# A streaming encoder step: the first microseconds reordered, with part of the squares moved to GpSimd

## The chip, the cores and the metric

The kernel runs on one core of one Trainium2 chip. The metric is the device time of one execution in microseconds (us). Three timed runs of the kernel before gave 1856.88, 1857.33 and 1860.25 us; the median, 1857.33 us, is the number to compare with.

## The reference, cut to what matters

Two layers of an encoder trunk are computed for 512 prompt frames and 32 decode frames, which the kernel handles together as 544 columns. All that the change touches is the very start of the first layer:

```python
xn = rmsnorm(x, g_mix)        # y = x * rsqrt(mean(x*x) + EPS) * g
(q_a, k_a, v_a, q_m, k_m, v_m, o_m, i_m, f_m, b_c, c_c, h_c) = jnp.split(xn @ w_in, offs, axis=-1)
ig = i_m + gb[0]
lf = log_sigmoid(f_m + gb[1])  # then a running sum and a running maximum over the frames of each chunk of 64
```

`i_m` and `f_m` are four columns each: the gates of the mLSTM, whose running sums and maxima are taken before its scores can be made.

## The kernel before

**Layout.** Features lie on the 128 partitions, frames on the free axis. `xT` holds x as 8 rows of k (k is the block of 128 input features), each 128 x 544. Every projection is a sum over k on TensorE. Products are made in split precision: an operand is cut into a high part (`xn_hi`, `w_hi`, made by ScalarE) and a low part (`xn_lo`, `w_lo`, made by VectorE as the difference), and each k takes six matmuls of 128 x 272 columns (two halves of the frames; low weight by high x, high weight by low x, high by high). These six are called a row step here.

**Weight units.** Weights come in units of 128 x 1024 (512 KB), numbered in the order of use: unit 0 holds the gates, units 1 and 2 the first two mLSTM query tiles (`ml` 0 and 1, result `mq`), 3 and 4 the key tiles (`mk`), and so on. `raw` has three buffers for them, `w_hi` and `w_lo` three. Their split is done one unit ahead of use: at the first step of unit n, ScalarE and VectorE split unit n+1 (line 991 and line 1184). In the opening loop only unit 0 is split (lines 973 and 1160).

**Normalisation.** The projections run on x times g, without the inverse root. The root is applied when a result leaves its bank. ScalarE squares the rows of x (line 970), VectorE adds them into `ssum` (line 1168), step `norm_sum` makes TensorE sum over the partitions (lines 527 and 528), VectorE takes the inverse root (lines 533 to 537), step `norm` makes TensorE spread it over all partitions (lines 779 and 786), and ScalarE copies it to `rstd` (lines 1033 and 1035).

**Order.** `build_layer` writes one list of steps, which every engine walks in that order, doing its own part of each; all engines are in order, and semaphores tie them. The opening list is: gates row steps 0 to 2, `norm_sum`, gates 3 to 5, `norm`, gates 6 and 7, then the `ml` tiles. The results land in two pairs of banks (`proj`, a pair by the parity of the tile), and a pair has to be read out before the tile after the next may start.

**The rows chain.** The read-out of the gates (lines 1208 to 1214, `gst`) ends in the semaphore `biased`. It starts eight small transfers on SyncE's queue that turn the gates into `rows`, 36 x 64. Step `rows_scan` 0 stands behind `ml` 1: VectorE waits for these transfers, starts log-sigmoid (line 1342, then ScalarE, then line 1345) and a scan of twelve small instructions (lines 1292 and 1293). Only then does it split unit 4, which TensorE needs for the first `mk` row step after `ml` 2.

## Time and profile before

| | |
|---|---|
| median of three runs | 1857.33 us |
| the profiled execution itself | 1860.14 us |
| its span in the trace | 1858.4 us |
| TensorE busy | 1797.5 us, 97% |
| VectorE busy | 943.7 us, 51% |
| ScalarE busy | 575.1 us, 31% |
| GpSimd busy | 0.4 us, 6 instructions |
| first matmul | 11.54 us into the span |

TensorE is busy nearly all the time, so the time can fall only where it stands still or runs at its lower clock. A busy matmul is not one at full speed: the page counts it as busy at either clock. The waits of the opening are read from the views that follow.

### The profile page before, as it was taken

The numbers are of one execution on the slowest core, as the hardware profiler recorded it, in microseconds if no ns is written. First come the engines' busy times: TensorE is split into PE (matmuls) and PEld (weight loads), VectorE is DVE, ScalarE is ACT, GpSimd is POOL, SyncE is SP. The second block draws the span as 40 slices with busy tenths as digits, with TensorE's granted clock in tenths as the row PEclk, the third lists the DMA queues.
The fourth block names the chain that finished last, engine by engine and source line by source line (L and its number), as shares of the span: only waits on it lengthen the run. The fifth ranks groups of instructions, "written<-read, shape, count | busy, mean of one in ns | idle before, by whom it ended". The sixth has DMA issues, their size and how long they took to land.

```text
span 1858.4 us, 33823 instructions
## 1 busy us (share of the span) xinstructions
PE 1797.5 (97%) x14460; PEld 1717.3 (92%) x14460; DVE 943.7 (51%) x2116; ACT 575.1 (31%) x1018; POOL 0.4 (0%) x6
## 2 busy tenths in 40 slices
PE   6999999999999999999999899999999999999996
PEld 6989888998899999999999798899889999999996
DVE  4674667544454434434565557755444443343344
ACT  4311445323432212212332124542333322122222
POOL 0000000000000000000000000000000000000000
PEclk9999999999999999999999999999999999999998
DMA  5213424323222222222322342242231222222232
GB/s 196 80 47 72 81 71 131 103 80 97 89 81 83 93 89 87 96 80 92 110 88 69 47 77 83 81 140 77 92 120 59 79 92 91 91 86 93 85 92 82
DMA packets 55692, 166.29 MB, mean 89 GB/s; under 512 B 10616, under 2 KB 13432, under 8 KB 55288
## 3 DMA queue, kind: packets, MB, share of 16 engines
q1 hardware_dynamic: 55544, 164.14, 29.2%
q8 instruction: 115, 1.88, 0.4%
q14 instruction: 33, 0.27, 0.1%
HBM read 152.92 MB, written 11.15 MB: 88 GB/s over the span
## 4 chain that ended last, share of the span: by engine, by line
PE 91%; DVE 6%; issue 2%; ACT 1%; DMA 0%; DVEq 0%; SPq 0%; ACTq 0%
PE proj L747 25%; PE proj L749 24%; PE proj L750 24%; PE work L935 2%; PE work L922 2%; PE work L951 2%; PE work L899 1%; PE work L786 1%; PE proj L737 1%; DVE w_lo L1184 1%; PE proj L738 1%; PE proj L739 1%; PE work L527 1%; PE work L808 1%; PE proj L742 1%
## 5 line engine op out<-in xcount | busy, mean ns | idle before, releaser
L750 PE MATMUL proj<-xg_hi,w_hi 128*128 128x272 f32 x1664 | 446.3, 287 | 0.0
L749 PE MATMUL proj<-xg_lo,w_hi 128*128 128x272 f32 x1664 | 446.0, 287 | 0.0
L1184 DVE TENSOR_TENSOR w_lo<-raw,w_hi 128x1024 fp32r<-128x1024 f32 (+1 forms) x269 | 324.3, 1206 | 125.7 <-ACT w_hi L991 125.0
L749 PE MATMUL proj<-xn_lo,w_hi 128*128 128x272 f32 x1376 | 376.0, 291 | 0.0
L750 PE MATMUL proj<-xn_hi,w_hi 128*128 128x272 f32 x1376 | 375.2, 291 | 0.0
L747 PE MATMUL proj<-xg_hi,w_lo 128*128 128x272 f32 x1664 | 347.0, 290 | 0.0
L991 ACT ACTIVATE w_hi<-raw 128x1024 fp32r<-128x1024 f32 (+1 forms) x269 | 277.9, 1036 | 170.4 <-PE proj L750 170.1
L749 PEld LDWEIGHTS proj<-xg_lo,w_hi 128*128 128x128 f32 x1664 | 313.4, 188 | 0.0
L750 PEld LDWEIGHTS proj<-xg_hi,w_hi 128*128 128x128 f32 x1664 | 313.2, 188 | 0.0
L747 PE MATMUL proj<-xn_hi,w_lo 128*128 128x272 f32 x1376 | 297.7, 298 | 14.2 <-DVE w_lo L1160 11.5
L749 PEld LDWEIGHTS proj<-xn_lo,w_hi 128*128 128x128 f32 x1376 | 264.1, 192 | 0.0
L750 PEld LDWEIGHTS proj<-xn_hi,w_hi 128*128 128x128 f32 x1376 | 263.5, 192 | 0.0
L747 PEld LDWEIGHTS proj<-xg_hi,w_lo 128*128 128x128 f32 x1664 | 259.5, 188 | 0.4
L747 PEld LDWEIGHTS proj<-xn_hi,w_lo 128*128 128x128 f32 x1376 | 218.9, 192 | 21.1 <-DVE w_lo L1160 11.5
L749 PE MATMUL proj<-hid_lo,w_hi 128*128 128x272 f32 x704 | 189.8, 289 | 0.0
L750 PE MATMUL proj<-hid_hi,w_hi 128*128 128x272 f32 x704 | 189.1, 286 | 0.0
L1266 DVE TENSOR_TENSOR xT<-xT,proj 128x272 f32<-128x272 f32 x160 | 62.8, 434 | 233.4 <-PE proj L750 233.4
L747 PE MATMUL proj<-hid_hi,w_lo 128*128 128x272 f32 x704 | 144.3, 286 | 0.0
L749 PEld LDWEIGHTS proj<-hid_lo,w_hi 128*128 128x128 f32 x704 | 132.3, 188 | 0.0
L750 PEld LDWEIGHTS proj<-hid_hi,w_hi 128*128 128x128 f32 x704 | 132.0, 187 | 0.0
L747 PEld LDWEIGHTS proj<-hid_hi,w_lo 128*128 128x128 f32 x704 | 109.7, 188 | 0.0
L1016 ACT ACTIVATE hid_hi<-hid 128x544 fp32r<-128x544 f32 x44 | 29.0, 660 | 222.9 <-DVE hid L1275 222.9
(265 smaller groups left out, 1859.4 us busy)
## 6 DMA issues: line engine op xcount, KB each, us to landing
raw<-in_weights SPq DMA_DIRECT2D x270, 512.0 KB, 3.5
xT<-in_x SPq DMA_DIRECT2D x4, 544.0 KB, 6.4
out_k_fm<-kh SPq DMA_DIRECT2D x8, 272.0 KB, 3.8
out_y_fm<-y SPq DMA_DIRECT2D x8, 272.0 KB, 2.6
out_p_att_v<-vtok_a SPq DMA_DIRECT2D x8, 256.0 KB, 2.0
out_mk_fm<-mkT SPq DMA_DIRECT2D x8, 256.0 KB, 4.1
xkT<-in_mem_kT SPq DMA_DIRECT2D x8, 256.0 KB, 3.2
xv<-in_mem_v SPq DMA_DIRECT2D x8, 256.0 KB, 3.8
```

The costliest lines, as they stand in the source:

```text
L527: nc.tensor.matmul(bank[:, n * t:n * t + n], x[:, P * t:P * t + P], columns, start=True, stop=True)
L737: mm(o, xl[:, c], wh, start=first, stop=False)
L747: mm(pb[h][:, 0:HALF], wl, xh[:, a:b], start=first, stop=False)
L749: mm(pb[h][:, 0:HALF], wh, xl[:, a:b], start=False, stop=False)
L750: last = mm(pb[h][:, 0:HALF], wh, xh[:, a:b], start=False, stop=final)
L922: last = mm(wk[3][:, 0:m], v, aT[0:kk, job(j) % 2, m * t:m * t + m], start=(t == 0), stop=(t == nt - 1))
L935: last = mm(wk[job(j) % 2][0:m, 0:N_MEM], qc[:, r, d, q0:q0 + m], mkT[:, 2 * h + d, :] if i < NQ else xkT[:, r, d, :], start=(d == 0), sto ...
L951: last = mm(wk[3][:, 0:SEQ], mv[:, t, c:c + P], pT[:, r, t, 0:SEQ], start=(t == 0), stop=(t == 1))
L991: af(w_hi[:, n % NHL, 0:nt, :], raw[:, n % RAW, 0:nt, :], ACT.Copy).then_inc(split_hi, 1)
L1016: af(hid_hi[:, j % HID, :], hid[:, j % 2, :], ACT.Copy).then_inc(S.hid_hi_s, 1)
L1184: v.tensor_tensor(w_lo[:, s, 0:nt, :], raw[:, r, 0:nt, :], w_hi[:, s, 0:nt, :].bitcast(F32), ALU.subtract).then_inc(split_lo, 1)
L1266: v.tensor_tensor(xT[:, j, a:b], xT[:, j, a:b], proj[s][h][:, 0:HALF], ALU.add).then_inc(slot_free[s], 1)
```

## The change

Only layer 0's opening changes, in these points:

- SyncE's queue: x rows 0 and 1, unit 0, x rows 2 and 3, unit 1, then the rest of x, the constants, unit 2. `mem` and `bias` go behind units 3 and 5.
- ScalarE: a copy of one column (`warm`) ahead of the first wait for x. Squares of rows 0, 1, 3, 5, 7 only. Units 0, 1 and 2 are split behind rows 0, 3 and 7.
- GpSimd squares rows 2, 4 and 6 and adds them up, five instructions on 128 x 544, each waiting for the one before. VectorE adds their sum to `ssum` last.
- TensorE: gates 0, `ml` 0 row 0, gates 1, `ml` 0 row 1, and so on to row 3, then gates 4 to 7, `norm_sum`, `ml` 0 rows 4 to 7, `ml` 1 rows 0 to 3, `norm`, `ml` 1 rows 4 to 7.
- The gates are copied out of their banks by ScalarE without `rstd`, right behind their last row step (`gates_out`), and VectorE multiplies the copies (4 x 544) once `rstd` is there. Steps `evac` 0 and 1, behind `norm`, do that and the read-out of `ml` 0. The eight transfers of `rows` hang on `evac` 0.

```diff
+SPLIT_AT = (0, 3, 7)
+SQ_ACT, SQ_POOL = (0, 1, 3, 5, 7), (2, 4, 6)
...
     gates = tile("gates", 0)
-    steps.extend([gates[0], ("norm_sum", 0), gates[1], ("norm", 0), gates[2]])
+    if l == 0:
+        tile("ml", 0)
+        g, m = ([("unit", (n, k, k + 1)) for k in range(KT)] for n in range(2))
+        early.update((0, 1))
+        held.update((0, 1))
+        for k in range(KT):
+            steps.extend([g[k], m[k]] if k < KT // 2 else [g[k]])
+        third = tile("ml", 1)
+        steps.extend([("gates_out", 0), ("norm_sum", 0), *m[KT // 2:], third[0], ("norm", 0), ("evac", 0), ("evac", 1), third[1]])
+    else:
+        steps.extend([gates[0], ("norm_sum", 0), gates[1], ("norm", 0), gates[2]])
 
     rows = [("params", 0), ("rows_scan", 0), ("rows_scan", 1), ("rows_last", 0), ("rows_carry", 0), ("rows_turn", 0), ("lam", 0), None]
     for n, ((kind, j), step) in enumerate(zip([("ml", n) for n in range(6)] + [("o", 0), ("o", 1)], rows)):
-        steps.extend(tile(kind, j))
+        if l or n > 1:
+            steps.extend(tile(kind, j))
...
                 load(g_first[:], dram["g_first"], p_g)
-                load(xT[:, 0:2, :], dram["x"][:, 0:2, :], p_x[0])
-                load(raw[:, 0], dram["weights"][0].rearrange("p (k c) -> p k c", c=P), raw_in[0])
-                for c in range(1, KT // 2):
+                for c in range(KT // 2):
                     load(xT[:, 2 * c:2 * c + 2, :], dram["x"][:, 2 * c:2 * c + 2, :], p_x[c])
+                    if c < 2:
+                        load(raw[:, c], dram["weights"][c].rearrange("p (k c) -> p k c", c=P), raw_in[c])
                 load(const[:], dram["consts"], p_c)
+                load(raw[:, 2], dram["weights"][2].rearrange("p (k c) -> p k c", c=P), raw_in[2])
                 load(par[:], dram["params"], p_par)
-                for n in range(1, RAW):
-                    load(raw[:, n], dram["weights"][n].rearrange("p (k c) -> p k c", c=P), raw_in[n])
-                load(m_in[:], dram["mem"], p_m)
-                load(bias[:], dram["bias"], p_bias)
...
+                    def spread_rows():
+                        sp.wait_ge(S.biased, 1)
+                        for q in range(2):
+                            for h in range(H_M):
+                                load(rows[h * NC_M:(h + 1) * NC_M, q, :],
+                                     gst[h:h + 1, q, :].rearrange("o (c t) -> o c t", c=NC_M), S.rows_spread)
...
                             if n == 0 and a == 0:
                                 for k in range(LA):
                                     weights(RAW + k)
+                                load(m_in[:], dram["mem"], p_m)
                             if a == 0:
                                 weights(n + LA + RAW)
+                            if (n, a) == (1, 0):
+                                load(bias[:], dram["bias"], p_bias)
...
+                        elif (kind, j) == ("evac", 0):
+                            spread_rows()
...
-                                pe.wait_ge(p_add, KT - 1)
+                                pe.wait_ge(p_add, len(SQ_ACT))
...
+                act.wait_ge(p_set, 1)
+                af(warm[:], one_t[:], ACT.Copy)
                 act.wait_ge(p_g, 16)
                 for k in range(KT):
                     if k % 2 == 0:
                         act.wait_ge(p_x[k // 2], 16)
-                    if k >= 3:
-                        act.wait_ge(p_add, k - 2)
                     af(xn_hi[:, k, :], xT[:, k, :], ACT.Copy, scale=g_first[:, k:k + 1]).then_inc(p_xh, 1)
-                    af(sq[:, k % 2, :] if k else ssum[:], xT[:, k, :], ACT.Square).then_inc(p_sq, 1)
-                    if k == 1:
-                        act.wait_ge(raw_in[0], 16)
-                        af(w_hi[:, 0], raw[:, 0], ACT.Copy).then_inc(split_hi, 1)
+                    if k in SQ_ACT:
+                        n = SQ_ACT.index(k)
+                        if n >= 3:
+                            act.wait_ge(p_add, n - 2)
+                        af(sq[:, n % 2, :] if n else ssum[:], xT[:, k, :], ACT.Square).then_inc(p_sq, 1)
+                    if k in SPLIT_AT:
+                        n = SPLIT_AT.index(k)
+                        act.wait_ge(raw_in[n], 16)
+                        af(w_hi[:, n], raw[:, n], ACT.Copy).then_inc(split_hi, 1)
...
-                            if b == units[n]["nk"]:
+                            if b == units[n]["nk"] and n not in PLAN.held:
                                 evacuate(n)
                         elif kind == "hi":
                             split(j)
+                        elif kind == "gates_out":
+                            act.wait_ge(unit_done, 1)
+                            for h, (a, b) in enumerate(HALVES):
+                                af(gst[:, 0, a:b], proj[0][h][0:H_M, 0:HALF], ACT.Copy)
+                                af(gst[:, 1, a:b], proj[0][h][32:32 + H_M, 0:HALF], ACT.Copy).then_inc(slot_free[0], 1)
...
-                    if k == 2:
-                        dve.wait_ge(split_hi, 1)
-                        v.tensor_tensor(w_lo[:, 0], raw[:, 0], w_hi[:, 0].bitcast(F32), ALU.subtract).then_inc(split_lo, 1)
                     dve.wait_ge(p_xh, k + 1)
                     v.scalar_tensor_tensor(out=xn_lo[:, k, :], in0=xT[:, k, :], scalar=g_first[:, k:k + 1],
                                            in1=xn_hi[:, k, :].bitcast(F32), op0=ALU.mult, op1=ALU.subtract).then_inc(p_xl, 1)
-                    if k:
-                        dve.wait_ge(p_sq, k + 1)
-                        if k >= 2:
-                            dve.wait_ge(p_add, k - 1)
-                        v.tensor_tensor(ssum[:], ssum[:], sq[:, k % 2, :], ALU.add).then_inc(p_add, 1)
+                    if k in SPLIT_AT:
+                        n = SPLIT_AT.index(k)
+                        dve.wait_ge(split_hi, n + 1)
+                        v.tensor_tensor(w_lo[:, n], raw[:, n], w_hi[:, n].bitcast(F32), ALU.subtract).then_inc(split_lo, 1)
+                    n = SQ_ACT.index(k) if k in SQ_ACT else 0
+                    if n:
+                        dve.wait_ge(p_sq, n + 1)
+                        if n >= 2:
+                            dve.wait_ge(p_add, n - 1)
+                        v.tensor_tensor(ssum[:], ssum[:], sq[:, n % 2, :], ALU.add).then_inc(p_add, 1)
+                dve.wait_ge(p_pool, 2 * len(SQ_POOL) - 1)
+                dve.wait_ge(p_add, len(SQ_ACT) - 1)
+                v.tensor_tensor(ssum[:], ssum[:], oc[:, 0, :], ALU.add).then_inc(p_add, 1)
...
+                            if l == 0:
+                                tile_read(dve, l, "gates", 0)
+                                v.tensor_tensor(gst[:, 0, 0:T], gst[:, 0, 0:T], rstd[0:H_M, :], ALU.mult)
+                                settle(v.tensor_tensor(gst[:, 1, 0:T], gst[:, 1, 0:T], rstd[0:H_M, :], ALU.mult))
...
+                        elif kind == "evac":
+                            evacuate(j)
...
+                done = 0
+                for n, k in enumerate(SQ_POOL):
+                    pool.wait_ge(p_x[k // 2], 16)
+                    nc.gpsimd.tensor_tensor(oc[:, min(n, 1), :], xT[:, k, :], xT[:, k, :], ALU.mult).then_inc(p_pool, 1)
+                    done += 1
+                    pool.wait_ge(p_pool, done)
+                    if n:
+                        nc.gpsimd.tensor_tensor(oc[:, 0, :], oc[:, 0, :], oc[:, 1, :], ALU.add).then_inc(p_pool, 1)
+                        done += 1
+                        pool.wait_ge(p_pool, done)```

**VectorE, the start of the opening.** `xn_lo` is a low part of x, `w_lo` of a weight unit, `ssum` the sum of squares. Before:

```order
L1162 SCALAR_TENSOR_TENSOR xn_lo<-xT,g_first,xn_hi 128x544 [waits p_xh,p_g]
L1162 SCALAR_TENSOR_TENSOR xn_lo<-xT,g_first,xn_hi 128x544 [waits p_xh]
L1168 TENSOR_TENSOR ssum<-ssum,sq 128x544 [waits p_sq]
L1160 TENSOR_TENSOR w_lo<-raw,w_hi 128x1024 [waits split_hi]
L1162 SCALAR_TENSOR_TENSOR xn_lo<-xT,g_first,xn_hi 128x544 [waits p_xh]
L1168 TENSOR_TENSOR ssum<-ssum,sq 128x544 [waits p_add,p_sq]
```

The same place now:

```order
L1187 SCALAR_TENSOR_TENSOR xn_lo<-xT,g_first,xn_hi 128x544 [waits p_xh,p_g]
L1192 TENSOR_TENSOR w_lo<-raw,w_hi 128x1024 [waits split_hi]
L1187 SCALAR_TENSOR_TENSOR xn_lo<-xT,g_first,xn_hi 128x544 [waits p_xh]
L1198 TENSOR_TENSOR ssum<-ssum,sq 128x544 [waits p_sq]
L1187 SCALAR_TENSOR_TENSOR xn_lo<-xT,g_first,xn_hi 128x544 [waits p_xh] x2
L1192 TENSOR_TENSOR w_lo<-raw,w_hi 128x1024 [waits split_hi]
```

The first low weight moves ahead of row 1, and a second one stands behind row 3.

**TensorE, around `norm`.** `work<-const,root` spreads the inverse root over the partitions. Before, it stands ahead of gates row 6:

```order
L749 MATMUL proj<-xn_lo,w_hi 128x272
L750 MATMUL proj<-xn_hi,w_hi 128x272
L779 MATMUL work<-const,root 128x32 [waits root_ready_0,p_c,free2]
L786 MATMUL work<-const,root 128x128 x4
L747 MATMUL proj<-xn_hi,w_lo 128x272 [waits p_xl]
```

Now it stands between rows 3 and 4 of `ml` 1:

```order
L767 MATMUL proj<-xn_lo,w_hi 128x272
L768 MATMUL proj<-xn_hi,w_hi 128x272
L797 MATMUL work<-const,root 128x32 [waits root_ready_0,p_c,free2]
L804 MATMUL work<-const,root 128x128 x4
L765 MATMUL proj<-xn_hi,w_lo 128x272 x2
```

There were six row steps ahead of it, and there are twenty now.

**VectorE, from the root to the wait for `rows`.** Before:

```order
L1213 TENSOR_SCALAR gst<-gst,par 4x544 [waits p_par,slot_free0]
L1214 TENSOR_SCALAR gst<-gst,par 4x544
L1184 TENSOR_TENSOR w_lo<-raw,w_hi 128x1024 [waits split_hi]
L1198 TENSOR_TENSOR mq<-proj,rstd 128x272 [waits unit_done]
L1198 TENSOR_TENSOR mq<-proj,rstd 128x272
L1184 TENSOR_TENSOR w_lo<-raw,w_hi 128x1024 [waits split_hi]
L1198 TENSOR_TENSOR mq<-proj,rstd 128x272 [waits unit_done]
L1198 TENSOR_TENSOR mq<-proj,rstd 128x272
L1342 SCALAR_TENSOR_TENSOR rows<-rows 36x64 [waits rows_spread_0]
```

Now:

```order
L1217 TENSOR_TENSOR w_lo<-raw,w_hi 128x1024 [waits split_hi]
L1242 TENSOR_TENSOR gst<-gst,rstd 4x544 [waits unit_done,slot_free0,free3,free2]
L1243 TENSOR_TENSOR gst<-gst,rstd 4x544
L1251 TENSOR_SCALAR gst<-gst,par 4x544 [waits p_par,own_dve]
L1252 TENSOR_SCALAR gst<-gst,par 4x544
L1231 TENSOR_TENSOR mq<-proj,rstd 128x272 [waits unit_done]
L1231 TENSOR_TENSOR mq<-proj,rstd 128x272
L1231 TENSOR_TENSOR mq<-proj,rstd 128x272 [waits unit_done]
L1231 TENSOR_TENSOR mq<-proj,rstd 128x272
L1382 SCALAR_TENSOR_TENSOR rows<-rows 36x64 [waits rows_spread_0]
```

Between the last `gst` instruction, which starts the eight transfers, and the wait for them stood one weight split, the read-out of `ml` 0, another split and the read-out of `ml` 1; only the two read-outs stand there now. The split of unit 4 still comes behind the scan that follows the last row shown.

## Rows read from the trace of the kernel before

**Rows 1.** The page, busy time of each engine, share, instructions.

```profile
PE 1797.5 (97%) x14460; PEld 1717.3 (92%) x14460; DVE 943.7 (51%) x2116; ACT 575.1 (31%) x1018; POOL 0.4 (0%) x6
```

**Rows 2.** Who TensorE waited for until 120 us: total, times, longest.

```profile
PE proj L747 <- DVE w_lo L1160: 11.5, 1, 11.5
PE work L527 <- DVE ssum L1168: 3.6, 1, 3.6
...
PE proj L747 <- DVE w_lo L1184: 0.3, 1, 0.3
```

**Rows 3.** Stretches: length, busy time (instructions) by engine, granted clock, DMA share, GB/s.

```profile
28.00:36.00 8.00, 8.00 (x67) 8.00 (x66) 3.96 (x8) 2.60 (x3) 0.00 (x0) 1.00 0.02 4
...
39.00:39.50 0.50, 0.50 (x7) 0.50 (x6) 0.00 (x0) 0.00 (x0) 0.00 (x0) 1.00 0.04 5
...
147.20:150.60 3.40, 1.56 (x18) 1.50 (x18) 3.37 (x2) 0.00 (x0) 0.00 (x0) 1.00 0.53 33
150.60:154.00 3.40, 3.40 (x18) 3.40 (x16) 0.02 (x1) 0.00 (x0) 0.00 (x0) 0.50 0.61 99
```

**Rows 4.** Timeline of ScalarE and VectorE, 0 to 19 us: start, duration, instruction.

```profile
5.50 1.28 ACT L969 ACT_TABLE_LOAD   x1 [5.50 <-DMA xT<-in_x]
...
6.80 0.75 ACT L969 ACTIVATE xn_hi<-xT,g_first 128x544 fp32r<-128x544 f32 x1
7.45 0.64 ACT L970 ACTIVATE ssum<-xT 128x544 f32<-128x544 f32 x1
...
8.00 0.73 ACT L969 ACTIVATE xn_hi<-xT,g_first 128x544 fp32r<-128x544 f32 x1
...
9.18 1.04 ACT L973 ACTIVATE w_hi<-raw 128x1024 fp32r<-128x1024 f32 x1
...
10.26 1.23 DVE L1160 TENSOR_TENSOR w_lo<-raw,w_hi 128x1024 fp32r<-128x1024 f32 x1
...
18.75 0.72 DVE L1168 TENSOR_TENSOR ssum<-ssum,sq 128x544 f32<-128x544 f32 x1
```

**Rows 5.** The four transfers of x, from issue to landing.

```profile
DMA to landing us min/median/max: 4.2/6.4/7.7
```

**Rows 6.** Timeline of TensorE, 23 to 30 us.

```profile
23.10 0.66 PE L747 MATMUL proj<-xn_hi,w_lo 128*128 128x272 f32 x2
...
24.46 0.66 PE L747 MATMUL proj<-xn_hi,w_lo 128*128 128x272 f32 x2
...
25.96 0.63 PE L779 MATMUL work<-const,root 32*128 32x32 f32 x2
...
28.82 0.41 PE L747 MATMUL proj<-xn_hi,w_lo 128*128 128x272 f32 x2
...
29.57 0.42 PE L747 MATMUL proj<-xn_hi,w_lo 128*128 128x272 f32 x2
```

**Rows 7.** Timeline of TensorE, layer 1's `norm_sum` and `norm`.

```profile
931.06 1.02 PE L527 MATMUL work<-ones,ssum 128*128 128x1 f32 x8 [0.67 <-DVE ssum L1333]
...
935.27 0.38 PE L779 MATMUL work<-const,root 32*128 32x32 f32 x2 [0.59 <-DVE root L537]
...
936.49 0.49 PE L747 MATMUL proj<-xn_hi,w_lo 128*128 128x272 f32 x2
```

**Rows 8.** Timeline of ScalarE, VectorE and SyncE's queue, 28 to 48 us.

```profile
28.26 0.60 ACT L1035 ACTIVATE rstd<-work 128x512 f32<-128x512 f32 x1 [1.44 <-PE work L786]
...
32.10 0.48 DVE L1214 TENSOR_SCALAR gst<-gst,par 4x544 f32<-4x544 f32 x1
...
32.62 6.04 SPq L565 DMA_DIRECT2D rows<-gst  x8
...
41.82 0.79 DVE L1198 TENSOR_TENSOR mq<-proj,rstd 128x272 f32<-128x272 f32 x2 [4.11 <-PE proj L750]
42.53 0.21 DVE L1342 SCALAR_TENSOR_TENSOR rows<-rows 36x64 f32<-36x64 f32 x1
...
46.85 1.23 DVE L1184 TENSOR_TENSOR w_lo<-raw,w_hi 128x1024 fp32r<-128x1024 f32 x1
```

More of the change, by code:

```diff
@@ L90, in lay_bias, with build_layer @@
     return out
-def build_layer(l, units, tiles, early):
+def build_layer(l, units, tiles, early, held):
     steps = []
@@ L269, in __init__ @@
     def __init__(self):
-        self.units, self.tiles, self.early = [], [], set()
-        self.steps = [build_layer(l, self.units, self.tiles, self.early) for l in range(DEPTH)]
+        self.units, self.tiles, self.early, self.held = [], [], set(), set()
+        self.steps = [build_layer(l, self.units, self.tiles, self.early, self.held) for l in range(DEPTH)]
         self.layer_units = [1 + max(u for m, _, _, u in self.tiles if m == l) for l in range(DEPTH)]
@@ L362, in hybrid_streaming_encoder_step @@
         one_t = sb("one_t", [P, 1])
+        warm = sb("warm", [P, 1])
         u_out = sb("u_out", [P, 2, 2, 2])
@@ L463, in hybrid_streaming_encoder_step @@
         p_x = [sem(f"p_x{c}") for c in range(KT // 2)]
-        y_done, e_out = sem("y_done"), sem("e_out")
+        y_done, e_out, p_pool = sem("y_done"), sem("e_out"), sem("p_pool")
         class Signals:
@@ L625, in _ @@
                                 load_memory(1)
-                            if u["kind"] == "gates":
-                                sp.wait_ge(S.biased, 1)
-                                for q in range(2):
-                                    for h in range(H_M):
-                                        load(rows[h * NC_M:(h + 1) * NC_M, q, :],
-                                             gst[h:h + 1, q, :].rearrange("o (c t) -> o c t", c=NC_M), S.rows_spread)
+                            if u["kind"] == "gates" and l:
+                                spread_rows()
                             if u["kind"] == "b" and u["j"] == 1:
@@ L1206, in evacuate @@
                         if kind == "gates":
[L1207 to L1211 removed]
+                            if l == 0:
+                                tile_read(dve, l, "gates", 0)
+                                v.tensor_tensor(gst[:, 0, 0:T], gst[:, 0, 0:T], rstd[0:H_M, :], ALU.mult)
+                                settle(v.tensor_tensor(gst[:, 1, 0:T], gst[:, 1, 0:T], rstd[0:H_M, :], ALU.mult))
+                            else:
+                                for h, (a, b) in enumerate(HALVES):
+                                    v.tensor_tensor(gst[:, 0, a:b], proj[s][h][0:H_M, 0:HALF], rstd[0:H_M, a:b], ALU.mult)
+                                    v.tensor_tensor(gst[:, 1, a:b], proj[s][h][32:32 + H_M, 0:HALF], rstd[32:32 + H_M, a:b],
+                                                    ALU.mult).then_inc(slot_free[s], 1)
+                                tile_read(dve, l, "gates", 0)
                             dve.wait_ge(p_par, 16)
@@ L1299, in _ @@
                                 split(n + LA)
-                            if b == units[n]["nk"]:
+                            if b == units[n]["nk"] and n not in PLAN.held:
                                 evacuate(n)
+                        elif kind == "evac":
+                            evacuate(j)
                         elif kind == "lo":
@@ L1540, in _ @@
                 nc.gpsimd.memset(ones[:], 1.0).then_inc(p_set, 1)
+                done = 0
[7 more added lines that the diff above has]
+                        done += 1
+                        pool.wait_ge(p_pool, done)
 def kernel(**inputs):
```

6 lines of the change are left out of this document (1 added, 5 removed).

## The prediction, written before the changed kernel ran

> **What bounds the kernel now.** I read the page first: TensorE is busy 97% of the span [rows 1], so a change of a few microseconds at the start counts only if TensorE's whole stream comes earlier. Then the waits of TensorE until 120 us [rows 2]: 11.5 us for the first low weight, 3.6 us for the sum of squares, and 0.3 us for a later `w_lo`. The last is small and matters most. It is the wait ahead of `ml` tile 3 (unit 4), and it says that at 48.1 us VectorE's chain and TensorE arrive together: any gain of TensorE before that point is kept only if the chain comes earlier too. Then the pace: a row step of six matmuls takes 24.46 - 23.10 = 1.36 us early on and 29.57 - 28.82 = 0.75 us from 28 us on [rows 6]. The first is TensorE at 1.2 GHz, the second at 2.4 GHz; the three row steps ahead of `norm` (25.96) began about 21.8 us, so the dense stream took some 6.2 us to the faster pace. At 147 us the granted clock fell after a stretch with TensorE busy 1.56 of 3.40 us and was back 3.4 us later [rows 3]. Last, the timeline of the rows chain [rows 8].
>
> **The start.** ScalarE's table load (1.28 us) waits for x before; now the `warm` copy draws it ahead. The first `xn_hi` starts at 5.5 instead of 6.80 [rows 4]. Steps on ScalarE, by the starts of its neighbours [rows 4]: `xn_hi` 0.65, a square 0.55, a `w_hi` 1.0. Row 0 with its square ends at 6.7. The last x now lands at about 3.1 + 7.7 = 10.8 us [rows 5], at some 544 KB in 1.3 us; unit 0 lands at about 6.7, unit 1 at 9.3, both in time. `w_hi` 0 runs 6.9 to 7.9; rows 1, 2, 3 with two squares take 3 x 0.65 + 2 x 0.55 = 3.05; `w_hi` 1 runs 10.95 to 12.0; `w_lo` 1 adds 1.23 [rows 4]. TensorE does gates row 0 at 9.3 (before 11.54), then stands until 13.3 and is fed from there on. VectorE's end of `ssum`: it has five `ssum` adds instead of seven but two more weight splits of 1.23, so it ends near 19.7 against 18.75 + 0.72 = 19.5 [rows 4]. TensorE no longer waits for it, since eleven row steps now stand ahead of `norm_sum`.
>
> **TensorE to the end of `ml` 1.** From 13.3 I let the low clock last 4.8 us, the middle between the two spans seen, 3.4 and 6.2 [rows 3, 6]. In it 4.8 / 1.36 = 3.5 row steps pass; the other 7.5 to `norm_sum` take 5.7 us: 23.8. `norm_sum` 1.1 [rows 7], eight row steps 6.0, so `norm` starts at 30.9; `norm` 1.2 [rows 7], four more row steps 3.0: `ml` 1 is done at 35.1. Before, its read-out began at 41.82 [rows 8], so TensorE is 6.4 us ahead.
>
> **The rows chain.** `norm` started at 25.96 before [rows 6] and starts at 30.9 now, five microseconds later, because twenty row steps stand ahead of it instead of six. It ends at 32.1; ScalarE's copy to `rstd` takes 0.60 [rows 8] and I allow 0.3 for its start: 33.0. Two multiplications of 4 x 544 (0.65 from start to start, as an add on 544 columns) and two additions (0.45 each) bring `biased` to 35.4; before it was 32.10 + 0.48 = 32.6 [rows 8]. Copying the gates out unscaled frees a bank that nobody waited for, and saves 0.4 us of the gates' read-out at most. Then the eight transfers: their issue takes 6.04 us and starts with `biased` [rows 8]; the last of their bytes moved around 39.3 us [rows 3], so they land 7.2 us behind `biased`, at 39.8 before. There they were hidden, since VectorE came to line 1342 at 42.53 [rows 8]. Now they land at 42.6, and VectorE, done with both read-outs at about 37, stands in front of them. Queued behind this wait on VectorE are the scan and then the split of unit 4, which ended at 46.85 + 1.23 = 48.1, that is 5.6 us behind line 1342 [rows 8]. So unit 4 is split at 48.2. TensorE starts `ml` 2 at 36.2 (it needs the bank of `ml` 0, whose read-out now stands behind the gates; 1.1 us of standing), ends it at 42.2 and waits 6.0 us. Net at this point: +0.1 us. The whole 6.4 us go into a new wait of 1.1 and 6.0.
>
> **The restart.** TensorE's stream there ran at 2.4 GHz before [rows 3]. After 6.0 us of standing it will be at 1.2 GHz, as after the 147 us stretch, which had less idle time. For 3.4 to 6.2 us each 1.36 us do the work of 0.75, a loss of 1.5 to 2.8; I take 2.1.
>
> **GpSimd beside VectorE.** GpSimd has only six tiny instructions in this trace [rows 1], so neither its speed nor what it does to VectorE is seen. Its five instructions run from about 8 us (x rows 2 and 3), in the stretch where VectorE makes `w_lo` 1. Low end: nothing, they run beside it. High end: VectorE stands still through each of the five. The nearest row is VectorE's own instruction on 128 x 544, 0.72 us [rows 4]; at twice that, 1.44, five are 7.2 us, less the 0.8 that VectorE has spare before `w_lo` 1: 6.4. All of it would pass into `w_lo` 1, `norm`, `biased` and unit 4. I take three instructions at 0.72, 2.2 us, since three have their operands before `w_lo` 1 is due. The low end is kept as an own case.
>
> On this the Trainium skill (SBUF — State Buffer, "Who interferes with whom") says that a VectorE instruction with two SBUF inputs contends with a GpSimd one that reads SBUF, and that the later one to issue stands still until the other is done. All the opening's VectorE instructions have two such inputs. By its GPSIMD Engine Reference ("Elementwise — side-by-side cycle accounting"), 4497 ns for 2048 columns, one of 544 would be an estimated 1.2 us and five 6.0. No run here shows either yet; by these two pages the high end would hold.
>
> **The sum.** On the profiled execution's own time: 1860.14 + 0.1 + 2.1 + 2.2 = 1864.5 us. That execution (span 1858.4) is 2.8 us over the median 1857.33, so in terms of the median: 1861.7 us, +4.4. By this kernel's own runs (1856.88 to 1860.25) about 0.2%, 3.7 us, is what a measurement can tell from no change.
>
> **The rivals.** (1) *GpSimd costs VectorE nothing.* The forecast without its third term: 1859.5. With the first clock rise early or late (+-0.7) and the restart 1.5 to 2.8, 1858 to 1861: no change that can be told. For it: nothing here shows a collision. (2) *Full collision.* 6.4 instead of 2.2: 1865.9. For it: GpSimd and VectorE both have work from 8 to 19 us, and each GpSimd instruction that asks while VectorE is busy would be next. Against it: GpSimd waits for x and for itself, so not every one can stand in the way. (3) *The gain is kept, faster than before.* Place: line 1342 and the split of unit 4. TensorE is 6.4 us ahead at the end of `ml` 1 and loses 1.1 at the bank; if unit 4 were split by 42.2, 5.3 us would remain: 1852.0. It needs `rows` by 36.6, that is 6 us earlier; it decides from 5 us earlier, where the wait gets too short for the clock to fall; each microsecond in between gives back one. Against it: the issue of the eight transfers alone takes 6.04 us [rows 8], and the order has `norm` behind twenty row steps. For it: only my positions of `norm` and of the clock's rise are computed; all durations are from rows. (4) *The change doesn't do what it says*: if unit 1 or x came late, the dense stream would begin after 13.3; it is a part of case 2's side, +1 to +3.
>
> **Chances.** Forecast (GpSimd costs 1 to 4 us) 0.42; rival 1 0.28; rivals 2 and 4 0.18; rival 3 and what lies between it and no change 0.12. Faster by over 0.2%: rival 3, 0.12. Slower by over 0.2% (from 1861.05): rivals 2 and 4 whole, 0.18; of the forecast five sixths, 0.35: 0.53. Within: 0.35. The forecast's own range is 1860 to 1864. The range with 8 in 10 takes in rival 1 and the most of rival 2, and on the low side part of the way to rival 3: 1855 to 1867.5.
>
> **What would show it.** In the changed kernel's waits TensorE's longest after the first is one for `w_lo` of line 1217 of about 6 us, ending between 47 and 52; its 3.6 us for `ssum` is gone. VectorE's wait at line 1382 is 5 us or more and is ended by a DMA. The granted clock shows 0.50 for a stretch in the wait or right behind it. First matmul at 9.3, dense stream from 13.3 (without collision) or up to 20 (with all of it); if `w_lo` takes more than 1.23 us or starts long after its `w_hi`, it is GpSimd. `biased` comes at 35 or later against 32.6. I am wrong if TensorE passes from `ml` 2 to `ml` 3 without a wait, or if `rows` lands before 40 us.

## The result and the profile after

Four runs of the changed kernel gave 1865.3 to 1872.99 us, median 1867.1; the kernel before had 1857.11 beside them (four runs). The ratio is 1.0057, 95% interval 1.0041 to 1.0073: slower, by 10.0 us between the medians where I had forecast 4.4. The profiled executions differ by less: 1865.3 against 1860.14, +5.2, and my sum for it was 1864.5. The profiled execution after was the fastest of its four, the one before was slower than its median.

The page after, busy time and waits of TensorE to 120 us (in total, times, longest):

```profile
PE 1798.6 (97%) x14460; PEld 1717.8 (92%) x14460; DVE 946.7 (51%) x2112; ACT 574.3 (31%) x1020; POOL 8.9 (0%) x11
```

```profile
PE proj L765 <- DVE w_lo L1192: 14.7, 2, 8.9
PE proj L765 <- DVE w_lo L1217: 5.7, 1, 5.7
PE proj L765 <- DVE mq L1231: 0.8, 1, 0.8
PE work L826 <- issue: 0.8, 1, 0.8
```

Against [rows 1] TensorE's busy time grew by 1.1 us, though its work is the same. Against [rows 2] the 3.6 us for `ssum` are gone, the first wait is split in two (8.9 and 5.8, with one row step between), and the 0.3 us ahead of unit 4 became 5.7: the wait that the forecast put there at 6.0.

VectorE and GpSimd at the start, then the rows chain and the first step of `ml` 3 (start, duration, instruction, idle time before it in brackets), one fence for each stretch and engine:

```profile
7.60 1.22 DVE L1192 TENSOR_TENSOR w_lo<-raw,w_hi 128x1024 fp32r<-128x1024 f32 x1 [0.66 <-ACT w_hi L996]
8.74 1.61 DVE L1187 SCALAR_TENSOR_TENSOR xn_lo<-xT,g_first,xn_hi 128x544 fp32r<-128x544 f32 x1
10.28 0.71 DVE L1198 TENSOR_TENSOR ssum<-ssum,sq 128x544 f32<-128x544 f32 x1
10.92 3.39 DVE L1187 SCALAR_TENSOR_TENSOR xn_lo<-xT,g_first,xn_hi 128x544 fp32r<-128x544 f32 x2
14.23 2.11 DVE L1192 TENSOR_TENSOR w_lo<-raw,w_hi 128x1024 fp32r<-128x1024 f32 x1
16.26 1.86 DVE L1198 TENSOR_TENSOR ssum<-ssum,sq 128x544 f32<-128x544 f32 x1
18.05 1.47 DVE L1187 SCALAR_TENSOR_TENSOR xn_lo<-xT,g_first,xn_hi 128x544 fp32r<-128x544 f32 x2
```

```profile
7.92 1.86 POOL L1584 TENSOR_TENSOR oc<-xT 128x544 f32<-128x544 f32 x1 [7.00 <-DMA xT<-in_x]
10.62 1.32 POOL L1584 TENSOR_TENSOR oc<-xT 128x544 f32<-128x544 f32 x1 [0.84 <-DMA xT<-in_x]
12.02 1.70 POOL L1588 TENSOR_TENSOR oc<-oc 128x544 f32<-128x544 f32 x1
13.80 1.46 POOL L1584 TENSOR_TENSOR oc<-xT 128x544 f32<-128x544 f32 x1
15.34 2.20 POOL L1588 TENSOR_TENSOR oc<-oc 128x544 f32<-128x544 f32 x1
```

```profile
45.82 0.22 DVE L1382 SCALAR_TENSOR_TENSOR rows<-rows 36x64 f32<-36x64 f32 x1 [5.79 <-DMA rows<-gst]
...
50.16 1.22 DVE L1217 TENSOR_TENSOR w_lo<-raw,w_hi 128x1024 fp32r<-128x1024 f32 x1
```

```profile
16.39 0.82 PE L765 MATMUL proj<-xn_hi,w_lo 128*128 128x272 f32 x2 [5.79 <-DVE w_lo L1192]
...
51.44 0.82 PE L765 MATMUL proj<-xn_hi,w_lo 128*128 128x272 f32 x2 [5.69 <-DVE w_lo L1217]
...
84.60 1.12 PE L826 MATMUL work<-diag,const 36*128 36x512 f32 x2
```

As long as GpSimd works, nearly every instruction of VectorE is slow: `w_lo` 1 takes 2.11 us for its usual 1.22, an addition 1.86 for 0.71, two `xn_lo` 3.39 for 1.47; from 18.05 on all are usual. The dense stream (the row steps of TensorE that follow one another without a wait) therefore starts at 16.39, 3.1 us after the 13.3 forecast. `norm` started at 34.14 for 30.9, the transfers of `rows` were there at 45.8 for 42.6, and unit 4 was split at 51.4, 3.3 us later than before [rows 8]. So TensorE was ahead of the kernel before by some 3.2 us at the end of `ml` 1 and not by 6.4, and the new waits of 0.8 and 5.7 us took these and 3.3 more. The last row above is the first score step of the mLSTM; before, it stood at 79.6:

```profile
79.60 1.12 PE L808 MATMUL work<-diag,const 36*128 36x512 f32 x2
```

So the opening is 5.0 us longer. I use this step below as the end of the opening. Here is the clock in `ml` 2, in the wait and behind it (stretch, length, busy time and instructions of PE, PEld, DVE, ACT, POOL, granted clock, where 1.00 is 2.4 GHz and 0.50 is 1.2 GHz, DMA share, GB/s):

```profile
39.49:45.60 6.11, 6.11 (x48) 6.04 (x48) 0.55 (x2) 0.00 (x0) 0.00 (x0) 1.00 0.02 3
45.60:51.40 5.80, 0.15 (x2) 0.00 (x0) 3.35 (x16) 5.30 (x8) 0.00 (x0) 0.74 0.40 124
51.40:55.20 3.80, 3.76 (x16) 3.77 (x17) 3.53 (x18) 2.27 (x3) 0.00 (x0) 0.50 0.45 138
```

In the first 20 us the column reads 1.00 although a row step takes 1.36 us (17.92 to 19.28), so there the lower pace is read from the steps and not from the column.

### The profile page after: what moved, and what is told of

It is laid out like the page before. It is cut to its first block, busy times and chain, and to the rows that moved or that the text cites. A ratio compares the mean times of both kernels' runs of the same rounds, so it can differ in the third digit from the quotient of the medians.

```text
span 1863.2 us, 33828 instructions
## 1 busy us (share of the span) xinstructions
PE 1798.6 (97%) x14460; PEld 1717.8 (92%) x14460; DVE 946.7 (51%) x2112; ACT 574.3 (31%) x1020; POOL 8.9 (0%) x11
## 4 chain that ended last, share of the span: by engine, by line
PE 92%; DVE 5%; issue 1%; ACT 1%; DMA 0%; SPq 0%; DVEq 0%; ACTq 0%
PE proj L765 25%; PE proj L767 25%; PE proj L768 24%; PE work L953 2%; PE work L940 2%; PE work L969 2%; PE work L804 1%; PE work L917 1%; PE proj L755 1%; PE proj L756 1%; PE proj L757 1%; PE work L541 1%; DVE w_lo L1217 1%; PE work L826 1%; PE proj L760 1%
## 5 line engine op out<-in xcount | busy, mean ns | idle before, releaser
L767 PE MATMUL proj<-xg_lo,w_hi 128*128 128x272 f32 x1664 | 449.3, 289 | 0.0
L768 PE MATMUL proj<-xg_hi,w_hi 128*128 128x272 f32 x1664 | 448.0, 287 | 0.0
L1217 DVE TENSOR_TENSOR w_lo<-raw,w_hi 128x1024 fp32r<-128x1024 f32 (+1 forms) x267 | 321.8, 1205 | 125.7 <-ACT w_hi L1014 124.9
L767 PE MATMUL proj<-xn_lo,w_hi 128*128 128x272 f32 x1376 | 374.4, 290 | 0.0
L768 PE MATMUL proj<-xn_hi,w_hi 128*128 128x272 f32 x1376 | 373.5, 290 | 0.0
L765 PE MATMUL proj<-xg_hi,w_lo 128*128 128x272 f32 x1664 | 346.1, 289 | 0.0
L765 PE MATMUL proj<-xn_hi,w_lo 128*128 128x272 f32 x1376 | 297.0, 298 | 23.6 <-DVE w_lo L1192 14.7
L767 PEld LDWEIGHTS proj<-xg_lo,w_hi 128*128 128x128 f32 x1664 | 314.2, 189 | 0.0
L768 PEld LDWEIGHTS proj<-xg_hi,w_hi 128*128 128x128 f32 x1664 | 313.7, 189 | 0.0
L767 PEld LDWEIGHTS proj<-xn_lo,w_hi 128*128 128x128 f32 x1376 | 262.9, 191 | 0.0
L768 PEld LDWEIGHTS proj<-xn_hi,w_hi 128*128 128x128 f32 x1376 | 262.0, 190 | 0.0
L765 PEld LDWEIGHTS proj<-xg_hi,w_lo 128*128 128x128 f32 x1664 | 260.4, 189 | 0.4
L765 PEld LDWEIGHTS proj<-xn_hi,w_lo 128*128 128x128 f32 x1376 | 217.8, 191 | 31.1 <-DVE w_lo L1192 15.0
L767 PE MATMUL proj<-hid_lo,w_hi 128*128 128x272 f32 x704 | 189.5, 288 | 0.0
L768 PE MATMUL proj<-hid_hi,w_hi 128*128 128x272 f32 x704 | 189.2, 288 | 0.0
L765 PE MATMUL proj<-hid_hi,w_lo 128*128 128x272 f32 x704 | 146.0, 289 | 0.0
L767 PEld LDWEIGHTS proj<-hid_lo,w_hi 128*128 128x128 f32 x704 | 132.5, 188 | 0.0
L768 PEld LDWEIGHTS proj<-hid_hi,w_hi 128*128 128x128 f32 x704 | 132.3, 188 | 0.0
L765 PEld LDWEIGHTS proj<-hid_hi,w_lo 128*128 128x128 f32 x704 | 110.6, 189 | 0.0
```

The source lines that it names most:

```text
L765: mm(pb[h][:, 0:HALF], wl, xh[:, a:b], start=first, stop=False)
L767: mm(pb[h][:, 0:HALF], wh, xl[:, a:b], start=False, stop=False)
L768: last = mm(pb[h][:, 0:HALF], wh, xh[:, a:b], start=False, stop=final)
L1217: v.tensor_tensor(w_lo[:, s, 0:nt, :], raw[:, r, 0:nt, :], w_hi[:, s, 0:nt, :].bitcast(F32), ALU.subtract).then_inc(split_lo, 1)
```

## The experiments

Ratios are to runs of the kernel before beside them on the same chip, with the 95% interval; rows of different experiments ran on different chips, so compare their ratios and not their medians. "Opening" is the start of the first score step in the one trace of each kernel; three traces of the kernel before had 79.6, 79.5 and 78.8, two of the changed one 84.6 and 85.4. The kernels of the table have 6 to 12 runs each, those before beside them 23 to 31.

| kernel | median us | ratio | opening |
|---|---|---|---|
| changed, again | 1869.23 | 1.0054 (1.0039 to 1.0068) | 85.4 |
| `nopool` | 1864.17 | 1.0031 (1.0019 to 1.0043) | 82.9 |
| `rows_late` | 1863.15 | 1.0027 (1.0014 to 1.0039) | 78.9 |
| `nopool_rows_late` | 1858.41 | 1.0000 (0.9989 to 1.0011) | 74.6 |
| `before_warm` | 1858.22 | 1.0001 (0.9989 to 1.0013) | 75.9 |
| `nprl_warm` | 1855.18 | 0.9987 (0.9974 to 1.0000) | 72.9 |
| `same_places` | 1862.81 | 1.0036 (1.0022 to 1.0050) | 84.3 |
| `before_moved` | 1860.81 | 1.0023 (1.0013 to 1.0034) | 77.9 |
| `nprl_places` | 1855.44 | 0.9985 (0.9971 to 0.9999) | 74.7 |
| `nprl_warm_places` | 1849.74 | 0.9967 (0.9954 to 0.9979) | 72.9 |
| `filled` | 1857.66 | 1.0010 (0.9999 to 1.0020) | 84.1 |
| `before_moved_64` | 1860.40 | 1.0021 (1.0012 to 1.0031) | 78.5 |

### GpSimd out, the rows steps later, and both

First the changed kernel as it is, beside the kernels made from it.

> The changed kernel as it is, to see how far its runs and its opening vary. Theory A (the rows chain sets the start of ml tile 3, GpSimd delays VectorE): TensorE waits 5 to 7 us for unit 4's low weight, the clock is at half for 3 to 7 us behind it, time 1865 to 1868. Rival B (most of the 10 us between the medians lies outside the opening): the start of ml tile 3 is within 3.5 us of before's 48.1 and the time is still 9 us above before.

`nopool`: ScalarE makes all eight squares.

```diff
-SQ_ACT, SQ_POOL = (0, 1, 3, 5, 7), (2, 4, 6)
+SQ_ACT, SQ_POOL = tuple(range(8)), ()
```

> Squares all on ScalarE and added on VectorE, GpSimd idle, all else as in the changed kernel. Theory A: no VectorE instruction of the opening is over its usual length; the dense stream starts at 13.8 us (one more square and one more add ahead of the second w_lo) against 16.4; biased, rows and unit 4 come 2.6 us earlier each; time 2 to 4 us under the changed kernel, 1863 to 1865. Rival C (GpSimd's collision costs nothing on the path): no change, or slower by the two added instructions, 1867 to 1868.

`rows_late`: GpSimd stays, but the rows steps of layer 0 stand one tile later in the list, so that unit 4 is split ahead of VectorE's wait for `rows`.

```diff
-    rows = [("params", 0), ("rows_scan", 0),
+    late = [None] if l == 0 else []
+    rows = [("params", 0)] + late + [("rows_scan", 0),
```

> Layer 0's rows steps stand one tile later (rows_scan 0 behind ml 2 instead of ml 1), so unit 4 is split ahead of the wait for the transfers; GpSimd stays. Theory A: TensorE's 5.7 us wait and the stretch at half clock behind it are gone, a wait of about 1 us before ml tile 4 appears; 6 to 8 us under the changed kernel, about 1859 to 1861 by its median, near before. Rival D (the order of the chain isn't what holds TensorE, the DMA landing is): a wait of 5 us appears elsewhere and the time stays at 1865 to 1868.

`nopool_rows_late`: both edits.

> Both edits. Theory A: the two add up, dense stream from 13.8 us and no wait over 1.5 us until 80 us; 5 us under before, 1851 to 1854. Rival D: as the changed kernel.

Taking GpSimd out gave 4.3 us (1.0054 to 1.0031) and, with the rows steps late, 5.0; the means of the runs themselves differ by 4.4 and 5.5 us, each to some 2.2. TensorE's waits in `nopool`:

```profile
PE proj L765 <- DVE w_lo L1192: 12.1, 2, 9.3
PE proj L765 <- DVE w_lo L1214: 5.7, 1, 5.7
```

The 5.7 us stay without GpSimd, as they should: that wait is the order's, not GpSimd's. In `rows_late` it is 0.9:

```profile
PE proj L766 <- DVE w_lo L1193: 15.1, 2, 9.3
PE proj L766 <- DVE w_lo L1218: 0.9, 1, 0.9
```

The opening got shorter by 6.1 us beside the mean of the two changed traces, the time by 5.0. Both kernels with late rows missed what was expected of them, by some 3 and 5 us: `nopool_rows_late` has an opening 5.0 us shorter than the kernel before and the same time. What was gained in the opening was lost behind it, and I first looked for the loss in the kernel before.

### Does the trace of before show a slow opening? And TensorE kept busy

Two more profiles of the kernel before:

> The kernel before, profiled a second time. Theory E (the profiled execution of before was a slow one in its opening; in most others TensorE's clock rises in the first dense burst, before the wait for the sum of squares): norm starts at 22 to 24 us instead of 25.96, the first ml scores at 75 to 77 instead of 79.6, and the time is 1854 to 1858. Rival F (the opening is always the same; the 4 us that the two comparisons differ by lie in later drops of the clock): norm at 25.9, first scores at 79.6.

> The kernel before, a third time; the same two expectations: E: first ml scores at 75 to 77 us, F: at 79.6.

The openings were 79.5 and 78.8 us, not the 75 to 77 of theory E. The trace that I had predicted from was a fair one in its opening, and this theory fell.

`before_warm` and `nprl_warm` let TensorE run matmuls on a constant tile, ahead of its first real step and ahead of a later one of the opening, so that the dense stream runs at 0.75 us a row step from its start. In both kernels made from `nopool_rows_late` the second group stands ahead of `ml` 0's first row step, as the edit shows; the expectation of `nprl_warm_places` further on names another place.

```diff
+                        if l == 0 and (kind, j) == ("unit", (1, 0, 1)):
+                            spin(14)
```

> The kernel before with extra matmuls of 128 x 512 on a constant tile, 30 from the start and 24 ahead of norm_sum, which fill TensorE's two waits of the opening; their results are not used. Theory E: every row step of the opening then takes 0.75 us, the first ml scores stand at 75 to 77 us, and the median is 0 to 2 us under before's, with less spread. Rival F: norm moves from 26 to 22.5 and the whole gains 3.5 to 4.5 us on before.

> The kernel of nopool_rows_late with the same kind of filling, 20 matmuls from the start and 14 between the first gates row and the first row of ml 0. Clock theory: the dense stream from 13 us runs at 0.75 us a row step from its first row; that saves 4.7 us x 0.445 = 2.1 us against nopool_rows_late, 1856 to 1857, and about 2 us under before. Rival: the stream is then held by VectorE's low parts and gains nothing, 1858.5.

`nprl_warm` was the first version not slower than before. `before_warm` again showed a shorter opening, by 3.7 us, and no gain, against the 3.5 to 4.5 us of rival F.

### Where the buffers lie

I then laid the traces over each other behind the opening, instruction by instruction, with the time at 1.2 GHz taken out. The kernels made from the changed one fell steadily behind in the feed-forward part of both layers, with no wait anywhere; three traces of before and that of `before_warm` did not. It can be read in one row for each kernel, of a stretch in which TensorE is busy all the time at a granted clock of 1.00. The row counts only what reads or writes `proj`, for PE, PEld, DVE and ACT; what matters is the number of PE's matmuls in 260 us. Before, after:

```profile
640.00:900.00 260.00, 260.00 (x2088) 260.00 (x2087) 34.68 (x88) 0.00 (x0) 1.00 0.28 88
```

```profile
640.00:900.00 260.00, 260.00 (x2079) 260.00 (x2079) 34.38 (x88) 0.00 (x0) 1.00 0.29 89
```

Nine matmuls fewer of 2088, 0.43%. Three traces of before and that of `before_warm` have 2088 or 2089, those of the kernels made from the changed one, with its tile, 2078 or 2079. By operand, the mean interval from a matmul to the next went from 124.4 to 126.2 ns for `hid_hi` by `w_lo`, from 124.4 to 125.7 for `xg_lo` by `w_hi` (126.4 in layer 0 of the first trace of the changed kernel), and from 126.6 to 125.5 for `hid_lo` by `w_hi`. The only thing that the change does to these is that its new tile `warm`, 128 x 1, takes 32 bytes of each partition ahead of the region from which the later buffers are laid out. Two edits, on the changed kernel and on the one before:

```diff
-        warm = sb("warm", [P, 1])
-                af(warm[:], one_t[:], ACT.Copy)
+                af(rstd[:, 0:1], one_t[:], ACT.Copy)
```

```diff
         one_t = sb("one_t", [P, 1])
+        warm = sb("warm", [P, 1])
```

> The changed kernel whole, but its new tile `warm` (128 x 1) is gone: the one-column copy goes into rstd instead, so every buffer behind it lies 32 bytes lower, where it lay in the kernel before. Theory M (where the buffers lie costs): in the traces of all kernels with `warm`, the down projection and the gate/up projection of both layers run their matmuls at other intervals (hid_hi by w_lo 126.24 ns for 124.4, xg_lo by w_hi 125.65 for 124.4, hid_lo by w_hi 125.5 for 126.6), by my sum 2.5 us in two layers, and the intervals go back: 1866.0, that is 2 to 3.5 us under the 1868.8 of the changed kernel (mean of six). Rival T (the intervals come from the timing of the weight transfers, moved by the new load order): 1868.8, intervals as in the changed kernel.

> The kernel before with one more tile of 128 x 1 that nothing uses, at the place where the changed kernel has `warm`: the buffers behind it lie 32 bytes higher. Theory M: 1860.8, that is 2 to 3.5 us over the kernel before, with no change in the opening (first score step at 79 us) and the intervals 126.2, 125.65 and 125.5 ns. Rival T: no change, 1858.3, intervals 124.4, 124.4 and 126.6.

> The changed opening without GpSimd and with the rows steps one tile later (1858.4 with `warm`, opening 5.0 us shorter than before), now without the tile `warm`. Theory M: 1855.6, so that 2.5 of the 5.0 us appear. Rival T: 1858.4.

> The same with 20 matmuls on a constant tile ahead of the first real one and 14 ahead of the third step of query tile 1, so that TensorE's clock is at 2.4 GHz when the dense stream starts (1855.2 with `warm`, opening 6.6 us shorter than before), now without the tile. Theory M: 1852.5, faster than before by 0.3%. Rival T: 1855.2.

The same row of `same_places`, then of `before_moved`:

```profile
640.00:900.00 260.00, 260.00 (x2088) 260.00 (x2088) 33.89 (x86) 0.00 (x0) 1.00 0.28 88
```

```profile
640.00:900.00 260.00, 260.00 (x2079) 260.00 (x2078) 34.65 (x88) 0.00 (x0) 1.00 0.28 87
```

The pace goes with the tile in both directions. Four pairs differ by it alone: 0.0018, 0.0023, 0.0015 and 0.0020 of 1857 us, so 3.3, 4.3, 2.8 and 3.7 us, mean 3.5. Only `before_moved` stands beside its partner in one experiment; the others are differences of two ratios, each to 3 us or so. An unused tile of four bytes makes the kernel before slower outside its interval (1.0013 to 1.0034). The intervals alone, over all these matmuls of both layers, make 2.5 us. The remaining microsecond can be the clock: against the kernel before beside them, the mean granted clock of the runs without the tile was higher, by 0.0011 in the mean of the four pairs, most of it in the last (0.9882 with the tile, 0.9907 without). Over the 102 runs of the kernel before, 0.001 of it goes with 1.2 us. And `nprl_warm_places` is faster than the kernel before by 0.33% (interval 0.21 to 0.46%).

`before_moved_64` has 64 bytes in place of 32:

```diff
+        warm = sb("warm", [P, 16])
```

> The kernel before with an unused tile of 128 x 16 (64 bytes a partition) in place of the one of 128 x 1 that moved the buffers by 32 bytes and cost 3.5 us. If the place within 64 bytes matters: intervals as in the kernel before (hid_hi by w_lo 124.4 ns, xg_lo by w_hi 124.4) and 1857.5. If any move costs, or a move by more costs more: intervals of 126.2 and 125.65 or others, 1860 or above.

```profile
640.00:900.00 260.00, 260.00 (x2085) 260.00 (x2084) 33.93 (x87) 0.00 (x0) 1.00 0.29 90
```

It did not come back: 1.0021, with the intervals at 125.7 (`hid_hi` by `w_lo`), 125.4 (`hid_hi` by `w_hi`, 124.0 before) and 125.2 (`xg_lo` by `w_hi`, in layer 0 alone). So it is not whether the place is a multiple of 64 bytes that decides. But its intervals make only 1.6 us of the 3.9 that the ratio says; the mean granted clock of its runs was 0.9872 for 0.9890 beside them, and that goes with some 2 us. Both moves tried slow the pace; which rule is behind it stays open.

### GpSimd's part: contention or a longer chain?

`pool_unused` is `nopool` with the same five instructions on GpSimd, whose results nobody uses; in `pool_sets` GpSimd does memsets, which write and don't read.

```diff
+                for n in range(30):
+                    pool.wait_ge(p_x[1], 16)
+                    nc.gpsimd.memset(oc[:, n % 2, :], 0.0).then_inc(p_pool, 1)
```

> ScalarE makes all eight squares (as in the kernel without GpSimd's part), and GpSimd does the same five multiplications and additions on 128 x 544 as in the changed kernel, whose results nobody uses. Theory C (GpSimd and VectorE slow each other down): VectorE's subtractions and additions beside it take up to twice as long (the 1.22 us subtraction 2.1, the 0.72 us addition 1.5 to 1.9), the last square sum comes 1.5 to 3 us later than without GpSimd, first score step 84 to 85 us (82.9 without GpSimd, 84.6 and 85.4 with). Rival L (only the length of GpSimd's own chain cost): VectorE's durations are 1.47, 1.22 and 0.72 us as usual, and the first score step is at 82.9.

> As before, but GpSimd does 30 memsets of 128 x 544 one after the other from the arrival of x rows 2 and 3 on: writes, no reads. If any use of the memory by GpSimd slows VectorE, its durations are up to twice the usual ones and the first score step is at 84 to 85. If only GpSimd's reads do, they are 1.47, 1.22 and 0.72 us and the first score step is at 82.9. I expect the latter, without a row that says so yet.

VectorE beside the unused work, and beside the memsets:

```profile
11.06 1.61 DVE L1187 SCALAR_TENSOR_TENSOR xn_lo<-xT,g_first,xn_hi 128x544 fp32r<-128x544 f32 x1
12.59 1.85 DVE L1198 TENSOR_TENSOR ssum<-ssum,sq 128x544 f32<-128x544 f32 x1
14.37 1.61 DVE L1187 SCALAR_TENSOR_TENSOR xn_lo<-xT,g_first,xn_hi 128x544 fp32r<-128x544 f32 x1
15.90 2.35 DVE L1192 TENSOR_TENSOR w_lo<-raw,w_hi 128x1024 fp32r<-128x1024 f32 x1
18.16 0.71 DVE L1198 TENSOR_TENSOR ssum<-ssum,sq 128x544 f32<-128x544 f32 x1
```

```profile
11.37 0.78 DVE L1187 SCALAR_TENSOR_TENSOR xn_lo<-xT,g_first,xn_hi 128x544 fp32r<-128x544 f32 x1
12.07 1.23 DVE L1192 TENSOR_TENSOR w_lo<-raw,w_hi 128x1024 fp32r<-128x1024 f32 x1
13.21 0.72 DVE L1198 TENSOR_TENSOR ssum<-ssum,sq 128x544 f32<-128x544 f32 x1
```

The trace with unused work shows contention, and the one with memsets that it comes with GpSimd's reads: the memsets ran from 7.9 to 26.1 us without a pause. With the reads `xn_lo` takes 1.61 us for 0.78, `w_lo` 2.35 for 1.23, and the opening is 87.1 us against 82.9 without. Beside the memsets nothing is slower, and the opening is 80.5. These are single traces, and the 87.1 and 80.5 were expected at 84 to 85 and 82.9: the openings differ by a microsecond or two for other reasons too, and it is the durations that show the cause. The unused work costs more than the real one, since VectorE then has all seven additions to do beside it. In the changed kernel GpSimd's chain ended at 17.5 us and VectorE added its sum at 23.4, so its length cost nothing. The Trainium skill (SBUF — State Buffer, "Who interferes with whom") says the same: two SBUF inputs on VectorE contend with a GpSimd instruction that reads SBUF, "not with one that only writes it". The traces agree on both halves.

### The price of the clock's fall

`filled` is `same_places` with 22 matmuls of 128 x 512 in the wait ahead of unit 4; they read `xn_hi`, and their results are not used.

```diff
+                        if l == 0 and (kind, j) == ("unit", (4, 0, 4)):
+                            for _ in range(22):
+                                mm(wk[0][:, 0:512], xn_hi[:, 0, 0:P], xn_hi[:, 0, 0:512], start=True, stop=True)
```

> The changed kernel without the tile `warm` (1862.8 median), with 22 matmuls of 128x512 on constant data in TensorE's wait of 5.7 us ahead of unit 4. The wait itself stays. Prediction's term (the clock falls in that wait and gives 2.1 us away): no stretch at 1.2 GHz near 48 us, 1861.1. Rival (the chip takes the same time at 1.2 GHz elsewhere): 1862.8.

The stretch from 52 to 58 us, without and with them:

```profile
52.00:58.00 6.00, 6.00 (x40) 6.00 (x39) 3.52 (x16) 1.52 (x2) 0.00 (x0) 0.77 0.46 143
```

```profile
52.00:58.00 6.00, 5.41 (x43) 5.41 (x44) 4.84 (x19) 2.84 (x4) 0.00 (x0) 1.00 0.31 87
```

The first three row steps behind the wait took 3.93 us without (51.27 to 55.20) and 2.37 with (52.59 to 54.96), so the fall costs 1.6 us on the spot. In this trace the gain was eaten again: the transfers of `rows` landed 8.2 us behind their first issue for 7.2, and the opening is the same. Yet the whole kernel went from 1.0036 to 1.0010, 4.8 us, and by the two intervals anything from 1.6 to 8. The profiled execution without and with, span and mean granted clock:

```profile
core 0: 1860.3 us, clock 0.988
```

```profile
core 0: 1851.0 us, clock 0.994
```

The second is the fastest of its 12 runs. Over all runs the mean granted clock was 0.9876 and 0.9916; the runs of before beside them had 0.9877 and 0.9890. The 0.0026 that remain are 9.7 us less at 1.2 GHz (twice 0.0026 of 1857). At a granted clock of 0.50 a row step takes 1.36 us (52.80 to 54.16 in `same_places`), 0.60 more than the 0.76 at 1.00, so they are worth an estimated 4.3 us, the 1.6 on the spot included. Both theories were too small, if the 4.8 hold.

That the filling brought the fewer falls elsewhere is not shown. The clock also falls at other places and for other lengths without such an edit. Behind the opening, the three traces of the kernel before have 42, 35 and 42 us at a granted clock of 0.50, that of `same_places` 37, that of `filled` 24. The mean granted clock of all runs moved by 0.0018 (`before_moved_64` against before) and by 0.0028 (`nprl_warm` to `nprl_warm_places`, each against before) where no wait was filled or made. And the profiled executions of `nopool_rows_late` and `nprl_places` have a fall of 10.2 us from 112 us on that none of the other sixteen traces has. `nopool_rows_late`, then before:

```profile
112.00:122.00 10.00, 10.00 (x56) 7.09 (x57) 2.13 (x4) 2.17 (x3) 0.00 (x0) 0.52 0.14 48
```

```profile
112.00:122.00 10.00, 9.22 (x72) 5.93 (x71) 5.95 (x7) 2.18 (x3) 0.00 (x0) 1.00 0.16 52
```

It is worth some 4.5 us, nearly what the opening of these two kernels gains. Whether their other runs have it is not known: the mean granted clock over the runs of `nopool_rows_late` is not below that of before (0.9882 for 0.9875).

## Why the prediction was right and where it was wrong

**Right.** The direction, the place and the order of events. TensorE's gain by the end of `ml` 1 went whole into the new wait for unit 4, forecast at 6.0 and measured at 5.7, with 1.1 forecast at the bank and 0.8 measured; `rows_late` takes this wait away and the gain appears. The clock fell in it. The 3.6 us for `ssum` were gone. The opening got 5.0 us longer (85.0 against 79.3, so 5.7, by the means of two and three traces), where the three terms of the sum, all of which lie in it, make 4.4.

**The step that failed: the sum ended with the opening.** Nothing in the forecast stands for the pace of the stream behind it, which the 32 bytes of the tile `warm` changed: 2.5 us by the intervals between matmuls, 3.5 by the ratios of four pairs of kernels. I costed the copy that fills the tile and not the tile's place, and no view of the trace of before could have shown it. With the opening's 5.0 to 5.7 this makes 7.5 to 9.2 of the 10.0 us, and the interval of the ratio is 7.6 to 13.6.

**The GpSimd term was too small.** I took three instructions at VectorE's 0.72 us, 2.2 us. In the trace VectorE lost 0.84 + 1.92 + 0.89 + 1.15 = 4.8 us in the four slow groups above, and the dense stream began 3.1 us later than forecast (16.39 for 13.3; 2.6 later than in `nopool`, which has one square and one addition more ahead of it). Of the time, two pairs of kernels give 4.3 and 5.0 us, each to 3 us or so. What failed is the choice of the low half of 0 to 6.4, by the nearest row of another engine. GpSimd's own instruction takes 1.3 to 2.2 us here. The rival of full collision, to which I gave 0.18, had the collision right; its full 6.4 us did not reach TensorE.

**The restart term had about the right size.** Forecast 2.1, measured 1.6 on the spot. The whole kernel moved by 4.8 us when the wait was filled, but by its interval that can be 1.6, and what the fewer falls elsewhere came from is not shown.

**That 1864.5 met the 1865.3 of the profiled execution was luck.** The missing 2.5 us were made up by the clock: behind the opening this trace has 36.4 us at the lower level where the one of before has 42.1. The table adds up, against the profiled execution before, the opening, the 2.5 us for the places, and 0.44 us (0.60 of 1.36) for each microsecond more at the lower level behind 85 us. It is an estimate from single traces. The spans are in microseconds.

| trace | opening | places | lower clock | sum | span, measured |
|---|---|---|---|---|---|
| changed | +5.0 | +2.5 | -2.5 | +5.0 | +4.8 |
| changed, again | +5.8 | +2.5 | +1.8 | +10.1 | +8.9 |
| `nopool_rows_late` | -5.0 | +2.5 | +3.5 | +1.0 | +0.3 |
| `nprl_places` | -4.9 | 0 | +3.0 | -1.9 | -4.0 |
| `before_warm` | -3.7 | 0 | +1.5 | -2.2 | -0.6 |
| `filled` | +4.5 | 0 | -8.0 | -3.5 | -7.4 |

All but `filled` come out within some 2 us.

**The conversion to the median** took off 2.8 us, because the one profile of before was slow for its kernel; the one of after was fast for its own. Single profiles can't settle 5 us here: the 102 runs of before span 1851 to 1863 us, and their time goes with their mean granted clock. Two readings were off by little: 33.0 and the four instructions behind it give 35.2 for `biased`, not 35.4, and the three row steps ahead of `norm` began at 21.6, not 21.8.

**Open.** What rule lies behind the places of buffers. What decides where the clock falls behind the opening, and so why `before_warm` gains 3.7 us in the opening and nothing in the whole, and why of the 5.0 us of `nopool_rows_late` 2.8 appear once the tile is gone and 2.2 do not (the intervals of these ratios are 2 us and more). The wait of 1.1 us at the bank and the order of the loads were not tried by themselves.

## What to carry to other kernels

A gain ahead of a chain is kept only as far as the chain comes earlier too: look for the smallest wait behind the change, and count what is queued behind the instruction that waits. Give GpSimd nothing that reads SBUF while VectorE, with two SBUF inputs, is on the path; memsets cost nothing here. When an edit adds or drops a tile, even of one column, look at the pace of the dense stream far away from it, and compare with a kernel that has the same places. And when two kernels differ by a few microseconds, look at the mean granted clock of all their runs before you put the difference down to the edit.
